# RMS norms of a two-layer hybrid decoder: square root and reciprocal in place of logarithm and exponential

## The edit

Every norm now takes the square root on ScalarE (`make_root`), which raises rstd_ready, and VectorE takes the reciprocal in place before its first use of the factor. `load_root` stands in the places of `load_ln`. At the gate norms VectorE does one reciprocal ahead of tile 0 and one ahead of tile 4. For ssq, ScalarE's root raises ssq_ready, VectorE's reciprocal raises rs_ready, and both engines wait for that.

```diff
-            def load_ln():
-                st.step(nc.scalar.activation(warm[:, :], con("eps"), ACT.Ln))
+            def load_root():
+                st.step(nc.scalar.activation(warm[:, :], con("eps"), ACT.Sqrt))
                 st.settle()

-            def make_rstd(idx, n, to):
+            def make_root(idx, n, to):

                 act.wait_ge(stat_done, idx + 1)
-                st.step(nc.scalar.activation(halves(to), sums(idx % NORMS), ACT.Ln, scale=1.0 / n, bias=con("eps")))
-                st.settle()
-                nc.scalar.activation(to, to, ACT.Exp, scale=-0.5).then_inc(rstd_ready, 1)
+                nc.scalar.activation(halves(to), sums(idx % NORMS), ACT.Sqrt, scale=1.0 / n, bias=con("eps")
+                                     ).then_inc(rstd_ready, 1)
...
                     act.wait_ge(ssq_ready, NCH + 1)
-                    st.step(nc.scalar.activation(ssq[:, :], ssq[:, :], ACT.Ln, scale=1.0 / D, bias=con("eps")))
-                    st.settle()
-                    nc.scalar.activation(ssq[:, :], ssq[:, :], ACT.Exp, scale=-0.5).then_inc(rs_ready, 1)
+                    nc.scalar.activation(ssq[:, :], ssq[:, :], ACT.Sqrt, scale=1.0 / D, bias=con("eps")
+                                         ).then_inc(ssq_ready, 1)
                     act.wait_ge(rs_ready, 1)
...  (modulate, and in the same way residual, on VectorE)
                 dve.wait_ge(rstd_ready, NORMS * L + idx + 1)
+                link(v.reciprocal(rstd, rstd))
...  (the gated output)
-                        dve.wait_ge(rstd_ready, NORMS * L + GATE + 1 + k // GT)
+                        if k % GT == 0:
+                            dve.wait_ge(rstd_ready, NORMS * L + GATE + 1 + k // GT)
+                            link(v.reciprocal(rg[k // GT], rg[k // GT]))
...  (the last norm)
+                    dve.wait_ge(ssq_ready, NCH + 2)
+                    v.reciprocal(ssq[:, :], ssq[:, :]).then_inc(rs_ready, 1)
                     dve.wait_ge(rs_ready, 1)
```

More of the change, by code:

```diff
@@ L856, in _ @@
                 if L:
-                    load_ln()
+                    load_root()
                 with act.Fori(0, KT) as k:
@@ L863, in _ @@
                     act.wait_ge(params_in, 48)
-                    load_ln()
-                make_rstd(NORMS * L + PRE_MIX, D, rstd)
+                    load_root()
+                make_root(NORMS * L + PRE_MIX, D, rstd)
                 if L == 0:
@@ L947, in _ @@
                 for g in range(GROUPS):
-                    load_ln()
-                    make_rstd(NORMS * L + GATE + g, D // GROUPS, rg[g])
+                    load_root()
+                    make_root(NORMS * L + GATE + g, D // GROUPS, rg[g])
                 with act.Fori(0, KT // 4) as i:
@@ L971, in _ @@
                     second_half(i, True)
-                load_ln()
+                load_root()
                 second_half(KT // 2 - 1, L == 0)
-                make_rstd(NORMS * L + POST_MIX, D, rstd)
-                load_ln()
+                make_root(NORMS * L + POST_MIX, D, rstd)
+                load_root()
                 with act.Fori(0, KT) as k:
@@ L980, in _ @@
                     nc.scalar.activation(sq[:, k, :], x[:, k, :], ACT.Square).then_inc(sq_ready, 1)
-                make_rstd(NORMS * L + PRE_FFN, D, rstd)
+                make_root(NORMS * L + PRE_FFN, D, rstd)
                 modulate(L, 1, 3 * KT)
@@ L1022, in _ @@
                         nc.scalar.activation(sq[:, n, :], f[:, n, :], ACT.Square).then_inc(sq_ready, 1)
-                    make_rstd(NORMS * L + POST_FFN, D, rstd)
+                    make_root(NORMS * L + POST_FFN, D, rstd)
                 else:
```

## What the kernel has to compute

```python
def _rmsnorm(x, g):
    y = xf * lax.rsqrt(jnp.mean(xf * xf, axis=-1, keepdims=True) + EPS)
    return (y * g).astype(x.dtype)

for i in range(DEPTH):                       # 2
    sh1, sc1, g1, sh2, sc2, g2 = split(silu(c) @ ada_w[i] + ada_b[i], 6)
    h = _rmsnorm(x, norm_pre_mix[i]) * (1.0 + sc1) + sh1
    mix = _token_mixer(h, ...)               # inside: two norms, one for each half of the gated SSD output
    x = x + g1 * _rmsnorm(mix, norm_post_mix[i])
    h = _rmsnorm(x, norm_pre_ffn[i]) * (1.0 + sc2) + sh2
    f = _swiglu(h, ...) if i % 2 == 0 else _moe_swiglu(h, ...)    # top 2 of 8 experts
    x = x + g2 * _rmsnorm(f, norm_post_ffn[i])
```

## Baseline

| what | value |
|---|---|
| time, median of 3 runs | 2057.71 us (2055.87 to 2061.11) |
| the profiled execution | 2059.96 us, span 2057.9 us |
| TensorE busy | 1927.6 us (94%) |
| VectorE busy | 1233.8 us (60%) |
| ScalarE busy | 846.2 us (41%) |
| GpSimd busy | 218.7 us (11%) |
| mean granted TensorE clock | 0.964 |
| DMA | 183 GB/s over the span |

### One profiled run, no edit

One profiled execution on the slowest core, in us unless ns is written; L12 is line 12 of the kernel. 1 busy time (PEld: TensorE's weight loads), 2 busy tenths in 40 slices (PEclk: granted clock), 3 DMA queues, 4 the chain that ended last, 5 costly groups with the idle time before them and its releaser, 6 DMA issues.

```text
span 2057.9 us, 36163 instructions
## 1 busy us (share of the span) xinstructions
PE 1927.6 (94%) x13204; PEld 1716.4 (83%) x13204; DVE 1233.8 (60%) x1783; ACT 846.2 (41%) x1030; POOL 218.7 (11%) x317
## 2 busy tenths in 40 slices
PE   4999999999999999987999999996599999999994
PEld 3888998997999999986889989995487878888884
DVE  3677667645523232336776666656565566888886
ACT  4332222454422122234322222635355456777774
POOL 3101211200000000001102212100100000000020
PEclk8999999999999999997999999997699999999997
DMA  9642443354234333325624333423547567999994
GB/s 337 236 165 93 133 133 108 128 210 150 96 132 142 104 134 132 118 76 201 241 92 140 127 101 129 151 82 125 186 144 264 194 204 249 362 385 383 382 385 171
DMA packets 146670, 376.99 MB, mean 183 GB/s; under 512 B 9712, under 2 KB 47024, under 8 KB 146080
## 3 DMA queue, kind: packets, MB, share of 16 engines
q1 hardware_dynamic: 119824, 274.61, 38.8%
q0 software_dynamic: 26768, 101.28, 13.6%
HBM read 340.06 MB, written 35.80 MB: 183 GB/s over the span
## 4 chain that ended last, share of the span: by engine, by line
PE 85%; DVE 4%; issue 4%; DMA 3%; ACT 2%; POOL 1%; DVEq 0%; POOLq 0%; ACTq 0%; SPq 0%
PE ps L1913 35%; PE ps L1921 17%; PE ps L2235 17%; PE ps L2256 4%; PE ps L1956 2%; PE ps L2105 1%; DMA adaw<-w_ada 1%; PE ps L1966 1%; PE ps L1935 1%; PE ps L2108 1%; PE ps L2106 1%; PE ps L2093 1%; DMA rawr<-w_gu 1%; PE ps L1988 1%; POOL wreg L737 0%
## 5 line engine op out<-in xcount | busy, mean ns | idle before, releaser
L1913 PE MATMUL ps<-h_hi,whi 128*128 128x272 f32 x2304 | 485.2, 292 | 7.1 <-DVE h_lo L1236 7.1
L1913 PE MATMUL ps<-h_lo,whi 128*128 128x272 f32 x2304 | 479.1, 289 | 0.0
L1913 PEld LDWEIGHTS ps<-h_hi,whi 128*128 128x128 f32 x2304 | 363.5, 189 | 49.8 <-issue 29.5
L1746 DVE TENSOR_TENSOR wlr<-rawr,whr 128x2048 fp32r<-128x2048 f32 (+1 forms) x162 | 322.1, 1993 | 121.3 <-ACT whr L1041 117.7
L1184 DVE TENSOR_TENSOR wlo<-raw,whi 128x1024 fp32r<-128x1024 f32 (+1 forms) x180 | 229.3, 1274 | 255.2 <-ACT whi L781 252.7
L1913 PEld LDWEIGHTS ps<-h_lo,whi 128*128 128x128 f32 x2304 | 363.5, 189 | 0.0
L781 ACT CAST whi<-raw 128x1024 fp32r<-128x1024 f32 (+1 forms) x180 | 193.7, 1076 | 347.5 <-PE ps L1921 342.1
L1041 ACT CAST whr<-rawr 128x2048 fp32r<-128x2048 f32 (+1 forms) x162 | 269.1, 1667 | 155.6 <-PE ps L2256 87.6
L1921 PE MATMUL ps<-h_hi,wlo 128*128 128x272 f32 x2304 | 311.7, 288 | 0.0
L1921 PEld LDWEIGHTS ps<-h_hi,wlo 128*128 128x128 f32 x2304 | 297.9, 188 | 0.0
L2235 PE MATMUL ps<-whr,hu_hi 128*128 128x512 f32 (+1 forms) x432 | 168.3, 390 | 7.0 <-DVE yu L1810 4.5
(11 more groups left out here) (411 smaller groups left out, 2683.2 us busy)
## 6 DMA issues: line engine op xcount, KB each, us to landing
rawr<-w_gu SPq DMA_DIRECT2D x90, 1024.0 KB, 9.7
adaw<-w_ada POOLq DMA_DIRECT2D x48, 1024.0 KB, 8.9
rawr<-w_dn SPq DMA_DIRECT2D x54, 768.0 KB, 9.5
raw<-w_mix SPq DMA_DIRECT2D x64, 512.0 KB, 3.4
raw<-w_gu SPq DMA_DIRECT2D x44, 512.0 KB, 3.3
raw<-w_out SPq DMA_DIRECT2D x32, 512.0 KB, 3.3
y_rows<-tables POOLq DMA_DIRECT2D x26, 512.0 KB, 2.9
raw<-w_xbc SPq DMA_DIRECT2D x24, 512.0 KB, 3.8
```

The source lines that it names most:

```text
L1746: v.tensor_tensor(ring_group(wlr, g).rearrange("p k s c -> p s k c"), raw_group(g), ring_group(whr, g).bitcast(F32).rearrange("p k s c -> ...
L1913: mm(ps[:, 2 * s + half, 0:HALF], whi[:, s, k * P:(k + 1) * P], a[:, k, half * HALF:(half + 1) * HALF], start=(n < 2), stop=False)
```

## Timing with the edit

Run time went up by 0.67%.

The changed kernel takes 2072.36 us (median of 5 runs, 2067.93 to 2075.21), the kernel before, run beside it on the same chip, 2059.2 us (5 runs, 2055.87 to 2061.11). The ratio is 1.0067, with a 95% interval of 1.0052 to 1.0082: slower by two thirds of a percent. The profiled execution of the changed kernel took 2072.36 us, its span is 2070.6 us against 2057.9; the mean granted clock is 0.964 in both, as a share of TensorE's full speed.

What follows compares the result with a forecast made beforehand. The prediction took TensorE to bound the kernel (85% of the chain), with norms serial where it stands still. 3.54 + 1.2 + 7.85 - 1.26 = +11.3 us on 2057.71 gave 2069.0 us, 8-in-10 range 2064 to 2076.

Steps and rivals of the forecast that it cites:

- The wide reciprocal: VectorE's reciprocal of 544 columns at a norm takes 3.51 us, by a line through 5 and 80 columns.
- Rivals 1: The wide reciprocal streams like other passes on VectorE, 0.69 us, so the kernel gets faster, 2049 us; chance 5%.
- 2 (4.44 us): VectorE's wide reciprocal is dearer, 4.44 us by the 80-column ratio: +17.8, 2075.5 us; chance 5%.
- The step from statistic to first use: At open-path norms, ScalarE's start to VectorE's first use goes from 2.78 to 4.35 us, +1.57 us a norm.
- The first norm: Layer 0 before the mixer: the reciprocal stands behind the coefficients in VectorE's order, +3.54 us in full.
- Layer 0 after the mixer: +1.57 us on VectorE's residual, but TensorE's sums were late already, so the next root starts +1.2 us later.
- Gate norms: Two in each layer, beside TensorE's slabs: cost 0, with some 2.3 us of cover left.
- Rival 3: The gate norms aren't hidden, VectorE's delay reaching slab weights or cast queue: up to 1.8 us a layer, 2072.6 us; 5%.
- Table loads: New loads at L873 in both layers and L1027 aren't held back by waits: cost 0, otherwise 1.28 us each.
- rival 4: Squares or copies aren't in the root's table, so loads return before seven serial roots: +9 more, 2078 us; 3%.
- Rival 5: The Trainium skill's drain beside table loads exists and is won back, 7 x 1.38 us off, about 2059.3 us; 2%.
- The last norm: Root and reciprocal over the 5 columns of ssq take 0.59 us against 1.85 us: -1.26 us.

Runs made afterwards that it cites:

- experiment 2: The kernel before with root and reciprocal at the four gate norms alone: 2058.54 us, 1.0011 of the kernel before.
- experiment 6: The kernel before with root and reciprocal at the small last norm alone: 2055.0 us, 0.9994 of the kernel before.
- Experiment 5: The changed kernel with the very first norm's reciprocal moved ahead of the conditioning: 2068.85 us, 1.0059 of the kernel before.
- experiments 1 and 2: 1: the changed kernel with its four gate norms back to logarithm and exponential, 2070.13 us, 1.0061; 2: the reverse edit in the kernel before, 2058.54 us.
- experiment 4: The changed kernel with the seven serial norms' factor set to one and no reciprocal there: 2056.48 us, 0.9998 of the kernel before.
- the fill: Constant matmuls, product unread, in six TensorE rests; in the changed kernel, with the opening of 9.14 us: 2064.84 us, 1.0038 of the kernel before.
- experiments 7 and 8: Constant matmuls in six TensorE rests; 7: kernel before with its last norm changed, 2059.16 us, 1.0011; 8: changed kernel, 2064.84 us, 1.0038.
- the version with the short fill: The kernel before with its last norm by root and reciprocal and fewer constant matmuls in six TensorE rests: 2053.28 us, 0.9975.

## Afterwards

### Why the prediction was right

The forecast was 2069.0 us, +11.3 us over the kernel before. Measured: 2072.36 us, +13.2 us by the medians, 12.7 us by the two spans. So the mechanism was right and the sum 1.4 to 1.9 us short. (The time itself is 3.4 us above 2069.0; 1.5 us of that come from the kernel before, whose median was 2059.2 us in this comparison and 2057.71 in the prediction's three runs.) Part of the agreement is luck: the second mixer (+2.90) and the routed experts (-2.98) moved by more than that error and cancel.

*The wide reciprocal.* Forecast 3.51 us by a line through 5 and 80 columns; measured 3.553. The line was right to 1.2% far outside its two points: the instruction costs 6.2 ns a column over the three widths measured (3553 - 192 over 539 columns is 6.24). Rivals 1 (streams, 0.69 us) and 2 (4.44 us) are out. The Trainium skill (VectorE: DVE Perf Modes, "First, the fixed hardware budget") gives the reciprocal a repeat count of 8; by the estimate of eight cycles a column 544 columns would be 4.5 us. The trace doesn't bear out that estimate, and its 3.55 us decide.

*The root.* Forecast 0.71 us, measured 0.714, x11.

*The step from statistic to first use.* Forecast 4.35 us and +1.57 a norm; measured 4.40 and +1.61, +1.62, +1.62 where VectorE's first pass follows directly, +1.51 where the sums of the next norm close the stretch. TensorE's waits for h_lo in layer 1, forecast as 9.6 us, were 9.91 and 9.54.

*The first norm.* Forecast +3.54 and a wait of 10.7 us; measured +3.49 and 10.78. (The stretch holds the arrival of the conditioning, and in experiments 2 and 6, which don't change it, it was 42.71 and 42.22 us where the kernel before had 43.15; the wait is the surer figure.) Experiment 5 shows the reason given, the place in VectorE's queue: taken out of it, the wait is 7.18.

*Layer 0 after the mixer.* Forecast +1.2, between 0.95 and 1.53 us from last square to root. The rows show 514.61 to 516.14: 1.53, the upper bound, and +1.48. I had let TensorE begin the sums early, after conditioning pieces of 6.53 us. But the pieces took only 3.64 us, at a granted clock of 1.00 where it was 0.55 before. They came after a rest of 0.80 us and not of 2.77; in the twelve traces the seven with a rest of 0.8 us all have 3.64 us and 1.00, the five with 2.77 us 4.93 to 6.53 us and 0.55 to 0.73. TensorE then stood still 4.18 us until the squares came: the squares set the pace, as in layer 1.

*Gate norms.* Forecast 0 with 2.3 us of cover; measured 0.00 in both layers, and experiments 1 and 2 agree. The eighth tile is ready at 446.98 and wanted at about 446.47 + 3.5 = 450.0, cover 3.0 us. The push was 1.2 us and not 1.8, so the cover is more than the forecast 2.3. Rival 3 is out.

*Table loads.* Forecast: none held back by a wait. The changed kernel at the router:

```profile
1449.49 1.28 ACT L1026 ACT_TABLE_LOAD   x1
...
1454.30 0.24 ACT L1026 ACTIVATE tables<-tables 128x40 f32<-128x40 f32 x1 [3.53 <-DVE tables L1595]
```

The load was done 3.5 us before its instruction could start. None of the 19 loads that are left stands between a `load_root` and the root behind it, with squares and copies between them, so rival 4 is out. Rival 5, a drain that would be won back, is out by experiment 4: from the root's start to VectorE's first use it has 0.81 us where the kernel before has 2.78, that is 1.97 less, and load and exponential are 1.94 us by their rows. They were worth what their rows say and no more.

*The last norm.* Forecast -1.26, measured -1.29.

*What the sum lacked.* +12.5 us in the norms against 11.3 forecast: 0.3 us is the upper bound in layer 0, 0.2 us the five steps that are 1.6 and not 1.57, and 0.8 us the stretch after layer 1's mixer, +2.42. There TensorE did the sums at a granted clock of 0.73 in place of 0.84; the root started 2.33 us after the last square in place of 1.53. Timeline of the changed kernel, which answers to the last of the earlier trace rows:

```profile
1422.87 10.39 PE L1970 MATMUL ps<-wreg,cst 128*128 128x272 f32 x32 [8.71 <-ACT wreg L979]
...
1429.65 1.32 ACT L979 ACTIVATE wreg<-xreg  x2 [0.61 <-DVE xreg L1278]
...
1433.29 0.71 ACT L797 ACTIVATE wreg<-ps,cst 128x544 f32<-128x544 f32 x1 [2.33 <-PE ps L1970]
```

The dense experts' opening is the other such place (+0.75): the chain that ended last, of the kernel before there,

```profile
519.05 9.90 PE ps L1935 x64
528.95 4.01 PE ps L1943 x32
```

and of the changed kernel:

```profile
525.56 10.65 PE ps L1939 x64
536.22 4.01 PE ps L1947 x32
```

The same 64 matmuls take 0.75 us longer here; with the fill, at full clock, they take 9.14 us. I had priced a wait of TensorE at its length only. What follows it can be dearer too, and a term for that was missing. It is 1.5 us between these two traces, but the table of experiments 7 and 8 shows the same kernel before with as late an end of the sums (2.39 us, experiment 6) and an opening of 10.43 us (experiment 2). So it belongs in the range, as up to 1 us more or less at each such place, and isn't shown to be a price of the longer rest.

### What to carry to other kernels

Price a reciprocal on VectorE by its columns: here it paid at 5 columns a partition (0.19 us for a load and an exponential) and lost at 544 (3.55 us). An estimate of the crossing, not run: the reciprocal takes 0.16 + 0.0062 us a column, and the exponential 0.24 us at 40 columns and 0.66 at 544, so 0.21 + 0.0008 a column; with the load of 1.28 the two meet at about 245 columns. Ask of each place in which engine's queue the new instruction stands and what that queue waits for next: the same 3.55 us cost nothing beside slabs, 1.6 us in place of ScalarE's pair, and 3.5 us behind a wait that it could have stood in front of. And behind a rest of TensorE allow for what the next matmuls can lose at the lower clock, 0 to 1.5 us at the norms measured here and 3 us behind one wait of 2 us; the same rest gave different losses in different executions.

### What the runs showed that was not expected

- The price of a rest of TensorE continues after it, and its length alone does not set it. The same 32 conditioning matmuls took 4.93 to 6.53 us after a rest of 2.77 us and 3.64 us after one of 0.80 us. Behind the same wait of 2.01 us in the second mixer the clock over 12 us was 1.00, 0.86 or 0.57. With constant matmuls in the rest layer 1's sums ran at 1.00.
- Constant matmuls in the rests pay only if they end in time: 24 calls in a rest of 7.0 us cost 3.7 us of delay at the sums' start, 15 calls none, and the version with the short fill is the fastest of this study (0.9975 of the kernel before, 0.9963 to 0.9987), 1.3 us of it by the last norm.
- Long stretches that no edit touched differ by 3 to 4 us between profiled executions: the first mixer 374.5 to 378.4 us, the second 380.9 to 384.4 in the kernels without a fill, the routed experts 551.4 to 554.8 without the kernel of experiment 4. A single span says nothing of a few microseconds in this kernel; the stretches around the edit do.
